# Nine expert slots, small products in two blocks a period, and two branches as rounded products

**Profile.** The page is one execution under the profiler, slowest core; times in us unless marked ns, Lnnn a source line. Parts: engine busy times, 40 slices in busy tenths (PEclk is TensorE's granted clock), DMA queues, the critical chain, the costliest instruction groups (busy, mean ns, idle before and its releaser), DMA issues.

```text
span 996.5 us, 12311 instructions
## 1 busy us (share of the span) xinstructions
PE 944.9 (95%) x5044; PEld 547.5 (55%) x5044; DVE 449.7 (45%) x973; ACT 242.4 (24%) x472; POOL 40.8 (4%) x39
## 2 busy tenths in 40 slices
PE   6999998989999999978999999999998999999995
PEld 5845677644333333338998866666776333333332
DVE  4545577453122222236488767744267122222224
ACT  2421334020000000015256465431242000000002
POOL 1013220100000000000000000000000000000000
PEclk9999999989999999999999999999997999999998
DMA  9442220568999999993663233345497999999993
GB/s 367 159 181 85 85 85 1 242 235 348 427 427 427 428 426 428 426 396 118 254 254 126 86 128 127 127 169 178 160 365 325 372 427 428 427 428 427 427 427 143
DMA packets 21071, 276.45 MB, mean 277 GB/s; under 512 B 2448, under 2 KB 2704, under 8 KB 3856
## 3 DMA queue, kind: packets, MB, share of 16 engines
q1 hardware_dynamic: 20720, 273.54, 67.4%
q10 hardware_dynamic: 288, 2.02, 0.5%
HBM read 274.51 MB, written 1.05 MB: 277 GB/s over the span
## 4 chain that ended last, share of the span: by engine, by line
PE 82%; DMA 8%; DVE 7%; ACT 1%; issue 1%; POOL 0%; POOLq 0%; SPq 0%; DVEq 0%; ACTq 0%
PE bank L1148 20%; PE bank L1164 10%; PE bank L628 6%; PE bank L1339 6%; PE bank L671 4%; PE bank L672 4%; PE bank L673 4%; PE bank L643 3%; DMA more_slots<-in_w_dn 3%; DMA weight_ring<-in_w_dn 3%; PE bank L1119 2%; PE bank L1005 2%; PE bank L706 2%; PE bank L1184 2%; PE bank L708 2%; PE bank L1121 2%
## 5 line engine op out<-in xcount | busy, mean ns | idle before, releaser
L1148 PE MATMUL bank<-more_slots,experts 128*64 128x512 f32 x592 | 134.3, 597 | 0.9 <-DMA more_slots<-in_w_gu 0.9
L1908 DVE TENSOR_TENSOR weight_rest<-weight_ring,w_hi 128x1024 fp32r<-128x1024 f32 (+1 forms) x72 | 83.8, 1193 | 61.9 <-ACT w_hi L1735 61.4
L1148 PE MATMUL bank<-weight_ring,experts 128*64 128x512 f32 x432 | 98.6, 598 | 0.5 <-DVE experts L1908 0.5
L1689 ACT ACTIVATE yg_hi<-bank 128x512 fp32r<-128x512 f32 x32 | 18.8, 594 | 265.8 <-PE bank L1164 265.8
L1908 DVE TENSOR_TENSOR resid<-resid,bank 128x512 f32<-128x512 f32 x72 | 48.3, 683 | 75.6 <-PE bank L1185 66.8
L1908 DVE TENSOR_TENSOR experts<-bank,consts 128x512 f32<-128x512 f32 x40 | 27.2, 690 | 121.2 <-PE bank L1121 118.3
L1735 ACT ACTIVATE w_hi<-weight_ring 128x1024 fp32r<-128x1024 f32 (+1 forms) x72 | 71.7, 1033 | 41.4 <-DMA weight_ring<-in_w_in 21.6
L1148 PEld LDWEIGHTS bank<-more_slots,experts 128*64 128x64 f32 x592 | 40.1, 137 | 74.2 <-issue 72.3
L671 PE MATMUL bank<-w_hi,x_lo 128*128 128x512 f32 (+1 forms) x176 | 70.3, 399 | 0.9 <-DVE x_lo L1916 0.9
L672 PE MATMUL bank<-w_hi,x_hi 128*128 128x512 f32 (+1 forms) x176 | 68.1, 387 | 0.0
L673 PE MATMUL bank<-weight_rest,x_hi 128*128 128x512 f32 (+1 forms) x176 | 67.5, 383 | 0.0
(11 more groups left out here) (311 smaller groups left out, 1374.2 us busy)
## 6 DMA issues: line engine op xcount, KB each, us to landing
more_slots<-in_w_gu SPq DMA_DIRECT2D x37, 2048.0 KB, 18.4
weight_ring<-in_w_gu SPq DMA_DIRECT2D x27, 2048.0 KB, 16.9
more_slots<-in_w_dn SPq DMA_DIRECT2D x17, 2048.0 KB, 19.7
weight_ring<-in_w_dn SPq DMA_DIRECT2D x15, 2048.0 KB, 22.5
weight_ring<-in_w_mg SPq DMA_DIRECT2D x8, 2048.0 KB, 8.0
weight_ring<-in_w_in SPq DMA_DIRECT2D x6, 2048.0 KB, 9.3
weight_ring<-in_w_in_a SPq DMA_DIRECT2D x5, 2048.0 KB, 7.7
weight_ring<-in_w_out SPq DMA_DIRECT2D x4, 2048.0 KB, 7.9
```

Source lines behind the costliest of these rows:

```text
L1148: t = e.matmul(f.ap[H64[y], :], xg[:, 4 * h + d, 64 * y:64 * y + 64], w[:, y, d, :], start=h == 0 and d == 0, stop=h == 1 and d == 3)
L1908: return e.tensor_tensor(o, a, b, op)
```

**Old kernel.**

| | before |
|---|---|
| median of three runs | 999.79 us (999.78 to 1003.66) |
| profiled execution, its time | 998.37 us |
| its span | 996.5 us |
| TensorE busy with matmuls | 944.9 us (95%) |
| VectorE busy | 449.7 us (45%) |
| ScalarE busy | 242.4 us (24%) |
| HBM read | 274.51 MB |
| experts' gate and up products waiting for loads (all of both stages) | 0.9 us |
| experts' down products waiting for loads | 1.8 us |

**Task.**

```python
# second block's mixers: four branches, each 256x512 @ 512x1024, gated and summed
ys = jnp.stack([y_a, y_b, y_c, y_d])
branch = jnp.einsum('nbsc,ncd->bsnd', ys, w_branch)
gates = jax.nn.sigmoid(mg.reshape(B, S, N_BRANCH, D_MODEL))
merged = jnp.sum(gates * branch, axis=2)
return merged @ w_out
# experts (both blocks): combine holds each token's two weights
hid = jax.nn.silu(jnp.einsum('td,edf->etf', t, w_gate)) * jnp.einsum('td,edf->etf', t, w_up)
hid = hid * combine.T[:, :, None].astype(hid.dtype)
out = jnp.einsum('etf,efd->td', hid, w_down)
```

**Patch.**

- The experts' stages get nine slots in place of seven (`NMORE` 6). To make room, the second mixers' buffers are laid out anew in several pieces, and the parameters of the second mixers and the final gain have no memory of their own: they are loaded into places of freed slots, by SyncE, in place of ScalarE's issue in `route`.
- The order in which the slots are first filled changes, and so do the waits: in the first stage the two new slots wait for nothing, in the second all six extra slots wait for the last branch's bank alone.
- The small products of a period stand in two blocks: one between the second gate half and the first up half (one `turn_hidden`, four scatters), one between the second up half and the first down half (two gathers, one `turn_select`). Before they stood in all six gaps.
- Branches 0 and 2, the last two, become three rounded products each. ScalarE writes the rounded part of each weight chunk and of the branch's input, VectorE the rest.

```diff
-NMORE = 4
+NMORE = 6
...
-    return [r[0], 3, 4, 5, r[1], r[2], 6] if tag == "_1" else [r[0], 3, 4, r[1], r[2], 5, 6]
+    return [7, 8, 3, r[0], 4, 5, r[1], r[2], 6] if tag == "_1" else [r[0], 3, 4, 5, 6, 7, 8, r[1], r[2]]
...
         product("gate", p, 0)
+        for j in range(2):
+            add("result", p - 2, j)
+        product("gate", p, 1)
         add("turn_hidden", p - 1)
-        add("result", p - 2, 0)
-        product("gate", p, 1)
+        for j in range(2):
+            for i in range(NT):
+                add("scatter", p - 2, j, i)
         add("turned_hidden", p - 1)
-        add("result", p - 2, 1)
-        add("scatter", p - 2, 0, 0)
+        for j in range(2):
+            for i in range(NT):
+                add("scattered", p - 2, j, i)
         product("up", p, 0)
-        add("gather", g, q)
-        add("scattered", p - 2, 0, 0)
-        add("scatter", p - 2, 0, 1)
         product("up", p, 1)
-        add("gathered", g, q)
-        add("scattered", p - 2, 0, 1)
         add("hidden", p)
-        add("scatter", p - 2, 1, 0)
+        for k in range(2):
+            add("gather", g, q + k)
+        add("turn_select", p + 1)
+        for k in range(2):
+            add("gathered", g, q + k)
+        add("turned_select", p + 1)
         product("down", p - 1, 0)
-        add("gather", g, q + 1)
-        add("scattered", p - 2, 1, 0)
-        add("scatter", p - 2, 1, 1)
         product("down", p - 1, 1)
-        add("gathered", g, q + 1)
-        add("scattered", p - 2, 1, 1)
-        add("turn_select", p + 1)
-        add("turned_select", p + 1)
...
@@ TensorE, branch_unit
+                if n in ROUNDED_BRANCHES:
+                    e.wait_ge(y_rested.sem, y_rested.at(n))
                 for k in range(4):
-                    t = e.matmul(f.ap, Y_OF[n][:, k, i * P:(i + 1) * P], wb[:, k, :], start=k == 0, stop=k == 3)
+                    rows = slice(i * P, (i + 1) * P)
+                    if n in ROUNDED_BRANCHES:
+                        if k % 2 == 0:
+                            e.wait_ge(branch_lo.sem, branch_lo.at((u // 2, k // 2)))
+                            _, wh, wl = (x.rearrange("p (k n) -> p k n", k=2) for x in branch_chunk(u // 2, k // 2))
+                        e.matmul(f.ap, y_lo[:, k, rows], wh[:, k % 2, :], start=k == 0, stop=False)
+                        e.matmul(f.ap, y_hi[:, k, rows], wh[:, k % 2, :], start=False, stop=False)
+                        t = e.matmul(f.ap, y_hi[:, k, rows], wl[:, k % 2, :], start=False, stop=k == 3)
+                    else:
+                        t = e.matmul(f.ap, Y_OF[n][:, k, rows], wb[:, k, :], start=k == 0, stop=k == 3)
...
@@ ScalarE
+            def split_branch(m):
+
+                first, n, half, _ = MERGES[2 * m]
+                if m > 4:
+                    e.wait_ge(*released["br{1}{2}".format(*MERGES[2 * m - 2])])
+                if half == 0:
...
+                    e.activation(y_hi, Y_OF[n], ACT.Copy).then_inc(y_parted.sem, y_parted.give(n))
+                e.wait_ge(load.sem(f"br{n}{half}"), load.value(f"br{n}{half}"))
+                for c in range(2):
+                    src, hi, _ = branch_chunk(m, c)
+                    e.activation(hi, src, ACT.Copy).then_inc(branch_hi.sem, branch_hi.give((m, c)))
+
             for m in range(8):
                 after = SPLIT2[9 + m]
+                if m >= 4:
+                    split_branch(m)
...
@@ VectorE
+            def split_branch(m):
+
+                first, n, half, _ = MERGES[2 * m]
+                if half == 0:
+                    e.wait_ge(y_parted.sem, y_parted.at(n))
+                    tt(y_lo, Y_OF[n], f32(y_hi), ALU.subtract).then_inc(y_rested.sem, y_rested.give(n))
+                for c in range(2):
+                    e.wait_ge(branch_hi.sem, branch_hi.at((m, c)))
+                    src, hi, lo = branch_chunk(m, c)
+                    tt(lo, src, f32(hi), ALU.subtract).then_inc(branch_lo.sem, branch_lo.give((m, c)))
...
@@ SyncE
                     if k < NSLOT + NMORE and load.place[name] >= NSLOT:
-                        e.wait_ge(*(early if k <= NSLOT else released[mixed]))
+                        if tag == "_2" or load.place[name] < 6:
+                            e.wait_ge(*early)
+                        elif load.place[name] == 6:
+                            e.wait_ge(*released[mixed])
...
-            fetch_mixers(MIX2_LOADS)
+            fetch_mixers(MIX2_LOADS[0:1])
+            e.wait_ge(*free_of(last_in("_1", PARAM_SLOT)))
+            e.dma_start(late_params, ins["params2"]).then_inc(got_params2, 16)
+            fetch_mixers(MIX2_LOADS[1:])
             f = bank[("br", 15)]
             fetch_experts("_2", (f.free, f.turn), "out1_2")
+            e.wait_ge(*free_of(last_in("_2", GAIN_SLOT)))
+            e.dma_start(final_gain, ins["final_gain"]).then_inc(got_final, 16)
...
-    nc = _bacc.Bacc("TRN2", target_bir_lowering=False, num_devices=1)
+    nc = _bacc.Bacc("TRN2", target_bir_lowering=False, num_devices=1, dynamic_dma_scratch_size=1024)
```

More of the change, by code:

```diff
@@ L149, in get, with __init__ @@
         return a
+class Arenas:
+    def __init__(self, pieces):
+        self.pieces = pieces
+    def get(self, *dims):
+        n = int(np.prod(dims))
+        return min((a for a in self.pieces if a.at + n <= a.size), key=lambda a: a.size - a.at - n).get(*dims)
 MIX1_LOADS = ["rw1", "rw0", "q_mem", "q_da", "k_da", "v_da", "mem_kv", "out0", "out1"]
@@ L272, in build @@
         resid = sb("resid", [P, NT, D])
-        late = sb("late_params", [P, max(qlen, D)])
-        tail = late[:, :]
         neg_half = sb("neg_half", [P, 32])
@@ L283, in PP @@
             at, n = qpos[name]
-            return tail[:, at + a:at + (n if b is None else b)]
+            return late_params[:, at + a:at + (n if b is None else b)]
         ident = C("ident")
@@ L327, in build @@
         stack1 = ExitStack()
-        size = 31000 + plen
+        size = 32820
         arena = Arena(stack1.enter_context(nc.sbuf_tensor("mixers_1", [P, size], F32)), size)
@@ L352, in build @@
         bonus, gate_rw = arena.get(2, S), arena.get(2, S)
-        nstat = arena.get(4 * NT + 64)
+        nstat = arena.get(4 * NT + 48)
         lam_s = arena.get(8)
@@ L434, in __init__ @@
                 with ExitStack() as own:
-                    size = 8500
+                    size = 8504
                     a = Arena(own.enter_context(nc.sbuf_tensor("experts" + tag, [P, size], F32)), size)
@@ L444, in __init__ @@
                     self.top, self.top_i = tops[:, k:k + 1], tops[:, k + 1:k + 2].bitcast(I32)
+                    a.get(2)
+                    self.head = a.at
                     self.xg_all = a.get(2 * KD * S)
@@ L473, in build, with piece @@
         stack2 = ExitStack()
[L474 to L477, removed]
+        PARAM_SLOT, GAIN_SLOT = 4, 5
+        def piece(name, size, dt=F32):
+            return stack2.enter_context(nc.sbuf_tensor(name, [P, size], dt))[:, :]
+        arenas = [Arena(piece("mixers_2a", memory_1.head), memory_1.head)]
+        x2_hi = piece("x2_hi", KD * S, F32R).rearrange("p (k s) -> p k s", k=KD)
+        merged = piece("merged", NT * D).rearrange("p (i d) -> p i d", i=NT)
+        w_hi = [piece(f"w_hi{c}", SLOT // 4, F32R) for c in range(3)]
+        n = 12600 - memory_1.head - 7168
+        arenas.append(Arena(piece("mixers_2b", n), n))
+        x2_lo = piece("x2_lo", KD * S, F32R).rearrange("p (k s) -> p k s", k=KD)
+        w_hi.append(piece("w_hi3", SLOT // 4, F32R))
+        n = 16440 + (PARAM_SLOT - 3) * SLOT - 15672
+        arenas.append(Arena(piece("mixers_2c", n), n))
+        late_params = piece("late_params", qlen)
+        arenas.append(Arena(piece("mixers_2d", 13696), 13696))
+        arena = Arenas(arenas)
         u_a, gate_b, q_c = arena.get(4, S), arena.get(4, S), arena.get(4, S)
@@ L487, in build @@
         y_d = xd_flat[:, 0:4 * S].rearrange("p (c s) -> p c s", c=4)
-        merged = arena.get(NT, D)
         hn2 = merged
@@ L507, in build @@
         half_b2 = arena.get(8)
-        xc, la, ti, tmp4 = (arena.get(4, S) for _ in range(4))
+        with nc.sbuf_tensor("recurrence", [P, 4, S], F32) as recurrence:
+            tmp4 = recurrence[:, :, :]
+        y_lo, y_hi = (stack2.enter_context(nc.sbuf_tensor(n, [P, 4, S], F32R))[:, :, :] for n in ("y_lo", "y_hi"))
+        wb_hi = [stack2.enter_context(nc.sbuf_tensor(f"wb_hi{c}", [P, SLOT // 4], F32R))[:, :] for c in range(2)]
+        xc, la, ti = (arena.get(4, S) for _ in range(3))
         y_c = xc
@@ L524, in build, with branch_chunk @@
         x_parted = Signals(sem("x_parted"), [(key, k) for key in ("hT2", "mergedT") for k in range(0, KD, 2)])
+        ROUNDED_BRANCHES = (0, 2)
+        b_chunks = [(m, c) for m in range(4, 8) for c in range(2)]
+        branch_hi, branch_lo = Signals(sem("branch_hi"), b_chunks), Signals(sem("branch_lo"), b_chunks)
```

(28 more changed lines are left out.)

**After the run.** Faster: a run takes 2.5% less time than it did.

The kernel after takes 974.9 us (median of four runs, 973.98 to 975.92) against 999.8 us before: a ratio of 0.975, interval 0.9731 to 0.9769. The profiled executions are 998.37 and 975.92 us, with spans of 996.5 and 974.0 us, so the traces have 22.5 of the 24.9 us to explain.

What follows compares the result with a forecast made beforehand. TensorE was taken to set the pace, with loads next to bind once its periods shorten. From 999.8 us, 14 for fewer interruptions, 2 for waits and 5 for rounded branches were subtracted, giving 979 us, range 970 to 989.

Steps and rivals of the forecast that it cites:

- Fewer interruptions of the products: Experts' stages: six interruptions a period become two, each costing about 0.28 us; 0.9 us a period, 14 us over sixteen periods.
- The slots cover the loads and the waits of 2.7 us go away: Both experts' stages: two more slots take 9.8 us off later loads, covering the order's gain and removing waits, 2 us more.
- two slots give back more than the order takes: Experts' stages: 9.8 us off the loads from two more slots covers the shorter periods' gain and also removes the load waits.
- Rounding the branches: Last two branches: 32 float32 products of 0.86 us each become three rounded ones, 0.69 us together; 5 us saved.
- The feared other side: Blocks wait for banks' readers, split branches hold ScalarE and VectorE: 0.8 us a period, 4 per branch half; 1008 us, slower 0.03.

**Why the prediction was right on the time, and where its terms were not.**

The main cause: an experts' stage had two lengths close to each other, and the change shortens both. TensorE's own work took 211.7 us in a stage (measured with nine slots and the small products still in six places, where it waits for no load), and the loads allowed 213 us (measured with seven slots and the small products in two blocks, where TensorE waits 8.8 us for them). With both changed the stages take 203.3 and 204.7 us. In whole times, all with the rounded branches: 995.5 us with seven slots and six places, 993.7 us with the two blocks alone, 988.5 us with the nine slots alone, 974.9 us with both. The single gains add up to 8.8 us, together they are 20.6 us. Counted in the two stages alone, without the start of the kernel and the entry into the second mixers, the blocks alone gave 0.9 us, the slots alone 3.4 us, both 18.8 us. The rest of the outcome is the rounding of the last two branches, without which the kernel takes 981.1 us.

**Time and direction: right, and in part by luck.** 974.9 us lies in the range of 970 to 989 us. The forecast of 979 us was 4 us too slow, because 21 us were forecast and 24.9 us came. Errors stood against each other in it: TensorE's saving in the experts' stages was forecast 5 us too small, while 2 us of waits did not go away and the first experts' stage began 2.5 us later, which no term had.

**Fewer interruptions of the products, forecast at 0.28 us each, 0.9 us a period, 14 us in all: right in kind, three sizes off.** The forecast took 3.51 us for a product inside a run, from three products at the stage's start (10.52 us for the three, with the ends of the run in it). Inside a pair it is 3.44 us. With that, one scatter placed alone (two rounded products, 0.46 us) cost 4.25 - 3.44 - 0.46 = 0.35 us beyond its work, and not 0.28. Six interruptions made two are four fewer, which at 0.28 us are 1.1 us and not the 0.9 us written; at 0.35 us they are 1.4 us, and a period went from 27.24 to 25.88 us. One block added to a period lengthened it by 0.38 us. Against that, the forecast multiplied by sixteen full periods, and only six in each stage are full. TensorE's own time, the stage less its waits for loads, fell from 211.7 to 202.1 us in the first stage and from 211.7 to 202.3 us in the second, 19 us in all.

**The slots cover the loads and the waits of 2.7 us go away: the first half nearly right, the second wrong.** That the shorter period alone runs into the loads was the right reading of the DMA engines' full use: 48 loads of 2.1 MB at 427 GB/s, 4.91 us each, need 236 us, more than the stage. With seven slots in use the first stage took 213.0 us, with nine 203.3 us: 9.8 us less, just two loads. In the second it went from 212.9 to 204.7 us, only 8.2. And the waits did not go away. They were 3.3 us in the two stages (the 2.7 us quoted left out 0.5 us of down products) and are 3.5 us now. Before, each stage had three, of 0.4 to 0.7 us, at one up and two down products near its end. Now the first stage has one of 1.1 us and the second two of 1.2 us, all at down products near the end. One row of TensorE's timeline before and one after; the product starts when its load has landed:

```profile
423.05 3.65 PE L1164 MATMUL bank<-more_slots,experts 128*64 128x512 f32 x16 [0.67 <-DMA more_slots<-in_w_dn]
```

```profile
942.65 3.65 PE L1203 MATMUL bank<-weight_ring,experts 128*64 128x512 f32 x16 [1.20 <-DMA weight_ring<-in_w_dn]
```

The step that failed is the claim that two slots give back more than the order takes. They gave 9.8 and 8.2 us, and TensorE's time fell by 9.6 and 9.4 us, where about 7 us a stage had been forecast. So the two lengths moved together and stand about where they stood to each other.

**The slots in the old order.** With the small products in six places, two more slots gave 7.0 us, though the stages held only 3.1 us of waits for loads. In the profiled executions the stages gave 1.7 us each. Another 3.1 us lie in the entry into the second mixers, from the last product of the first experts to the first compression product: 40.9 us against 44.0 us with seven slots. This entry goes with the granted clock and not with the slots: it took 40.9 to 42.5 us in the five kernels whose clock was 1.00 there, the kernel before with its seven slots among them (42.3), and 43.9 and 44.0 us in the two with 0.58 and 0.51.

**Rounding the branches, forecast at 5 us: right.** Undoing it alone gave 5.7 us back in the second mixers. Three rounded products at 0.23 us replace one float32 product at 0.86 us. The Trainium skill, FP8 and Floating Point Precision, section TensorE Precision Notes, says that true FP32 takes four passes through the array; the trace comes near it, with 0.86 us for a float32 product against 0.23 us for a rounded one at the same 512 columns, 3.7 times. The spacing of the rounded ones in the branches, from TensorE's timeline after:

```profile
659.63 0.39 PE L1385 MATMUL bank<-wb_hi,y_lo 128*128 128x512 f32 x1
659.86 0.40 PE L1386 MATMUL bank<-wb_hi,y_hi 128*128 128x512 f32 x1
```

ScalarE and VectorE did take the extra copies and differences in their idle time: no wait of TensorE for a branch chunk shows in its list.

**The feared other side** was that blocks of five and three small products wait for their banks' readers, and that the copies for the branches hold ScalarE and VectorE. TensorE's list of waits after shows neither in the experts' periods nor in the branches; the waits for `yg_lo`, at the last pair alone, are 5.4 us before and 5.4 us after.

**Not forecast:** the first experts' stage began 2.5 us later. Of this, 2.4 us are in the first 64 full matmuls of the kernel, 14.13 us before and 16.55 us after, which the change does not touch.

**What to carry to other kernels.**

When an engine is 98% busy and the DMA engines are full in the same stretch, neither list of waits says what a change is worth: each limit hides the other, and the few microseconds of waiting are only about the difference of the two. Compute both lengths from rows, here 48 loads at 4.91 us less what is loaded ahead, and the products with their small ones; a change of one is worth little more than the gap to the other. Compare kernels stage by stage as well: here 4 to 5 us of a difference in whole times came from places that the edit did not touch. Where rounded and float32 products alternate, count the blocks as well as the products, and take the price of an undisturbed product from the middle of a run.

**What the hardware showed that was not expected.**

The first 64 matmuls of the kernel on a full array took 14.13 us before and 16.55 us after. The windows from 12 to 16 us, of the kernel before and of the kernel after (stretch, its length, busy us and instructions of PE, PEld, DVE, ACT and POOL, granted clock, DMA share, GB/s):

```profile
12.00:16.00 4.00, 4.00 (x19) 3.50 (x20) 0.00 (x0) 1.60 (x3) 0.00 (x0) 1.00 1.03 419
```

```profile
12.00:16.00 4.00, 4.00 (x10) 3.19 (x11) 0.00 (x0) 1.52 (x3) 0.00 (x0) 1.00 1.03 416
```

TensorE was busy throughout and the granted clock reads 1.00 in both, yet one got 19 matmuls through and the other 10. The profiles of the five other kernels, with the same instructions there, have 14.78 to 16.25 us for the group, so it differs from one profile to the next by up to 2.4 us. What sets it stays open.

Behind the first experts' stage the granted clock differed, and not with the number of slots. For the 5 us in which the second mixers' first products run, it was 0.58 with seven slots and the small products in two blocks, 0.51 with seven slots and the small products in six places (the lower level of 1.2 GHz for most of it), and 1.00 in the kernel before, which has seven slots too, and in all kernels with nine. In the 13 us ahead of it TensorE had been busy for 6.1 us before, 6.2 after, and 6.4 and 7.0 in the two with the lower clock. The rows of the kernel before, of the kernel after and of that with seven slots and two blocks:

```profile
455.00:460.00 5.00, 4.12 (x33) 4.13 (x33) 5.00 (x12) 5.00 (x11) 0.00 (x0) 1.00 0.00 0
```

```profile
447.00:452.00 5.00, 4.73 (x36) 4.76 (x37) 4.96 (x13) 4.97 (x10) 0.00 (x0) 1.00 0.00 0
```

```profile
456.00:461.00 5.00, 5.00 (x24) 5.00 (x25) 4.96 (x12) 3.83 (x8) 0.00 (x0) 0.58 0.00 0
```

33 and 36 matmuls against 24 in 5 us go with an entry into the second mixers that is 1.4 to 3.1 us longer in the two kernels with the lower clock. No run here was made to tell what brings the clock down.

The loads ran at 427 GB/s for over 150 us on end while TensorE, VectorE and ScalarE worked. The Trainium skill, DMA: Bandwidth & Descriptors, section Where 436 GB/s comes from, puts the ceiling of the SBUF ports at 435.2 GB/s; over these long stretches the trace agrees, at 98% of it (single windows of 4 us read up to 450 GB/s, at a DMA share of 1.08, so short windows are rough). The same section says that for transfers from HBM the limit of about 358 GB/s binds, a stack's 716 GB/s divided by two cores; this trace, with one core at work, differs, and the measured 427 GB/s decides.
